# A broadcast row in the rounded type, and in another place: the first gate of a decoder layer on eight cores

**Trace summary.** How to read it: one execution, slowest core, us unless ns; L and a number is a source line. 1 busy time by engine, 2 the same in 40 slices (tenths; PEclk the granted TensorE clock), 3 DMA queues, 4 the chain that set the end, 5 groups by cost and what they waited for, 6 DMA issues and landing times.

```text
span 371.2 us, 4953 instructions; the slowest of 8 cores (368.4 to 371.2 us)
## 1 busy us (share of the span) xinstructions
PE 353.6 (95%) x1808; PEld 290.4 (78%) x1808; DVE 310.1 (84%) x400; ACT 216.8 (58%) x309; POOL 44.5 (12%) x35
## 2 busy tenths in 40 slices
PE   0999999999999999999999999999999999999993
PEld 0887777888888887899888888877877888888883
DVE  0558675889999999938999799789969998898885
ACT  1657243721013576756532398698389996987942
POOL 0102000077433920000000000020000000000000
PEclk9999999999999999999999999999999999999997
DMA  7999999723579999999599999979999999999921
GB/s 183 312 320 337 325 324 289 265 97 113 161 237 279 321 331 329 343 306 323 180 288 315 349 331 338 308 252 281 332 341 343 329 310 318 342 332 332 296 97 57
DMA packets 29052, 104.52 MB, mean 282 GB/s; under 512 B 3490, under 2 KB 3746, under 8 KB 28900
## 3 DMA queue, kind: packets, MB, share of 16 engines
q1 hardware_dynamic: 28228, 102.60, 85.0%
q0 software_dynamic: 368, 1.31, 1.1%
q10 hardware_dynamic: 432, 0.30, 0.3%
HBM read 103.67 MB, written 0.52 MB: 281 GB/s over the span
## 4 chain that ended last, share of the span: by engine, by line
PE 65%; issue 26%; DVE 3%; DMA 2%; POOL 1%; ACT 1%; POOLq 0%; ACTq 0%; DVEq 0%
PE bank L1262 18%; PE bank L1264 18%; PE bank L1263 18%; PE bank L1502 4%; PE bank L1286 3%; DMA vecs<-vec_in 2%; PE bank L1313 2%; DVE wsplit L809 2%; PE bank L1302 1%; DVE zt L809 1%; PE bank L1296 1%; PE bank L1514 1%; PE bank L1462 0%; POOL o_sq L489 0%; DVE z L1124 0%
## 5 line engine op out<-in xcount | busy, mean ns | idle before, releaser
L538 ACT ACTIVATE wsplit<-stage 128x1024 fp32r<-128x1024 f32 x51 | 53.0, 1061 | 49.5 <-DMA stage<-weights_in 34.3
L809 DVE TENSOR_TENSOR wsplit<-stage,wsplit 128x1024 fp32r<-128x1024 f32 x51 | 63.0, 1267 | 6.4 <-ACT wsplit L538 6.1
L1262 PE MATMUL bank<-xt,wsplit 128*128 128x512 f32 x128 | 51.4, 402 | 0.8 <-DVE xt L880 0.8
L1264 PE MATMUL bank<-xt,wsplit 128*128 128x512 f32 x128 | 49.9, 390 | 0.0
L1263 PE MATMUL bank<-xt,wsplit 128*128 128x512 f32 x128 | 49.9, 390 | 0.0
L809 DVE TENSOR_TENSOR wsplit<-mlp_stage,wsplit 128x1024 fp32r<-128x1024 f32 x31 | 35.8, 1216 | 0.8 <-ACT wsplit L538 0.8
L538 ACT ACTIVATE wsplit<-mlp_stage 128x1024 fp32r<-128x1024 f32 x31 | 31.3, 1058 | 2.2 <-PE bank L1264 1.8
L1262 PEld LDWEIGHTS bank<-xt,wsplit 128*128 128x128 f32 x128 | 24.0, 188 | 7.6 <-issue 1.8
L1264 PEld LDWEIGHTS bank<-xt,wsplit 128*128 128x128 f32 x128 | 24.0, 188 | 5.2
L809 DVE TENSOR_TENSOR wsplit<-rows_stage,wsplit 128x1024 fp32r<-128x1024 f32 x23 | 27.2, 1218 | 0.7
L1263 PEld LDWEIGHTS bank<-xt,wsplit 128*128 128x128 f32 x128 | 24.1, 188 | 4.4
(11 more groups left out here) (211 smaller groups left out, 761.6 us busy)
## 6 DMA issues: line engine op xcount, KB each, us to landing
stage<-weights_in SPq DMA_DIRECT2D x51, 512.0 KB, 14.1
mlp_stage<-weights_in SPq DMA_DIRECT2D x31, 512.0 KB, 17.9
stage<-mod_in SPq DMA_DIRECT2D x23, 512.0 KB, 13.2
rows_stage<-weights_in SPq DMA_DIRECT2D x23, 512.0 KB, 16.6
keys_stage<-mod_in SPq DMA_DIRECT2D x11, 512.0 KB, 14.1
zt_stage<-weights_in SPq DMA_DIRECT2D x11, 512.0 KB, 12.7
stage<-xtok_in SPq DMA_DIRECT2D x7, 512.0 KB, 14.0
x_stage<-weights_in SPq DMA_DIRECT2D x6, 512.0 KB, 11.4
```

The costliest lines, as they stand in the source:

```text
L538: act.activation(split_part(s, 0), staged_unit(p), ACT.Copy).then_inc(hi_made, 1)
L809: return v.tensor_tensor(into, value, high.bitcast(F32), ALU.subtract)
L1262: mm(into, stationary(0), moving(0), start=start, stop=False)
L1264: return mm(into, stationary(1), moving(0), start=False, stop=stop)
```

**Starting point.**

| | before |
|---|---|
| time, median of 3 runs | 372.16 us (371.88 to 373.9) |
| profiled execution, its own time | 372.95 us |
| span of its slowest core (of all: 368.4 to 371.2) | 371.2 us |
| TensorE matmuls busy | 353.6 us, 95% |
| VectorE busy | 310.1 us, 84% |
| ScalarE busy | 216.8 us, 58% |
| granted TensorE clock of the cores | 0.994 to 0.998 |
| mean rate from and to memory | 282 GB/s |

**Reference program.**

```python
sh1, sc1, gt1, sh2, sc2, gt2 = split(silu(c) @ ada_w + ada_b, 6)
h = rms_norm(x, norm_mix_g) * (1 + sc1) + sh1
q, k, v, g = split(h @ w_in, [1024, 2048, 4096])     # 4 heads; g has 2048 columns
q, k = rotate_pairs(q), rotate_pairs(k) / 16
o = rms_norm(retention(q, k, v))                     # decayed causal scores times v
x = x + (1 + gt1) * ((silu(g) * o) @ w_out)          # gt1: one row of 1024, for all tokens
h = rms_norm(x, norm_mlp_g) * (1 + sc2) + sh2
x = x + (1 + gt2) * (square(relu(h @ w1)) @ w2)
out = rms_norm(x, final_norm_g)
```

**Modification.** The row is treated like a unit of the ring: ScalarE rounds `gt1_sum` into a high part and VectorE makes the low part, both after the gate weights and before the first tile of x. TensorE no longer sums it in the middle of the first gate pair. It does so between the last transposed queries' read and the scores, with four matmuls by `ones_r` (fp32r): high and low part into bank 2, and the same into bank 3. ScalarE reads bank 2 behind the high parts of the first score set and bank 3 behind those of the second; the fifth and sixth score set, which write these banks, wait for it. The second gate's row stays as it was, with its semaphore counted from one.

```diff
--- before.py
+++ after.py
@@ -128,6 +128,8 @@
 
     released[slot] = p
 SPLIT_UNITS = [unit for unit in STREAM if unit[0] in ("w", "x")]
+GATE1_ROW = ("row", GT1)
+SPLIT_UNITS.insert(SPLIT_UNITS.index(("x", 0)), GATE1_ROW)
 SPLIT_INDEX = {unit: s for s, unit in enumerate(SPLIT_UNITS)}
 
 
@@ -324,7 +326,7 @@
         q_read, q_roped, qt_done, qt_read = sem("q_read"), sem("q_roped"), sem("qt_done"), sem("qt_read")
         row_done, row_read, mod_cols_done, mods2_done = sem("row_done"), sem("row_read"), sem("mod_cols_done"), sem("mods2_done")
         sc_done, sc_masked, sc_hi, sc_read = sem("sc_done"), sem("sc_masked"), sem("sc_hi"), sem("sc_read")
-        gated = sem("gated")
+        gated, gate1_read = sem("gated"), sem("gate1_read")
         low_paired, low_summed, low_joined = sem("low_paired"), sem("low_summed"), sem("low_joined")
         rowsum_done, rowsum_read = sem("rowsum_done"), sem("rowsum_read")
         u_done, sums_shifted, u_made, u_hi, u_read = sem("u_done"), sem("sums_shifted"), sem("u_made"), sem("u_hi"), sem("u_read")
@@ -640,16 +642,11 @@
             weights_hi(W_Q, 2)
             weights_hi(W_Q + 2, KT - 2)
 
-            def gate_row(n, banks, into):
-
-                act.wait_ge(row_done, n + 1)
-                for i in range(2):
-                    last = act.activation(into[:, half(i)], bank[banks[i]][:, :], ACT.Identity, bias=ones[:, 0:1])
-                last.then_inc(row_read, 1)
-
-            weights_hi(W_G, 8)
-            gate_row(0, (2, 3), gate1)
-            weights_hi(W_G + 8, 5)
+            def gate_half(i, b, into):
+
+                return act.activation(into[:, half(i)], bank[b][:, :], ACT.Identity, bias=ones[:, 0:1])
+
+            weights_hi(W_G, 13)
             for n in range(2):
                 act.wait_ge(qt_done, n + 1)
                 act.activation(qt[:, 4 * n:4 * n + 4, :], four(bank[(2, 3)[n]][:, :]), ACT.Copy).then_inc(qt_read, 1)
@@ -661,6 +658,10 @@
             silu_gate(0)
             silu_gate(1)
             weights_hi(W_G + 13, 3)
+            s = SPLIT_INDEX[GATE1_ROW]
+            act.wait_ge(mod_added, summed_through(("bias", GT1)))
+            act.wait_ge(unit_used, s - SPLIT_SLOTS + 1)
+            act.activation(split_part(s, 0), gt1_sum[:, :], ACT.Copy).then_inc(hi_made, 1)
             split_hi(("x", 0))
             split_hi(("x", 1))
             silu_gate(2)
@@ -690,6 +691,9 @@
 
             for n in range(8):
                 score_high(n)
+                if n < 2:
+                    act.wait_ge(unit_used, through(GATE1_ROW))
+                    gate_half(n, 2 + n, gate1).then_inc(gate1_read, 1)
             split_hi(("x", 2))
             act.wait_ge(rowsum_done, 1)
             act.activation(rowsum[:, :], bank[ROWSUM_BANK][:, :], ACT.Copy).then_inc(rowsum_read, 1)
@@ -785,7 +789,10 @@
                     if (i, kt) >= (0, 4):
                         split_hi(mlp_unit(i, kt))
                     if (i, kt) == (0, 5):
-                        gate_row(1, (5, 2), gate2)
+                        act.wait_ge(row_done, 1)
+                        for n, b in enumerate((5, 2)):
+                            last = gate_half(n, b, gate2)
+                        last.then_inc(row_read, 1)
                     if kt == 4 and i and MLP_ORDER[i - 1][0] == 1:
                         hidden(MLP_ORDER[i - 1][1])
                     if kt == 7 and i in TURNS:
@@ -1042,6 +1049,9 @@
                 mod_step(SH2, i, sh2_sum[:, :])
                 mod_step(GT2, i, gt2_sum[:, :])
 
+            s = SPLIT_INDEX[GATE1_ROW]
+            dve.wait_ge(hi_made, s + 1)
+            low(split_part(s, 1), gt1_sum[:, :], split_part(s, 0)).then_inc(split, 1)
             token_unit(0)
 
             def mask(h):
@@ -1157,7 +1167,7 @@
             weights_lo(W_MLP, 2)
 
 
-            dve.wait_ge(row_read, 1)
+            dve.wait_ge(gate1_read, 2)
             dve.wait_ge(late_in, 16)
             for n in range(2):
                 if n == 0:
@@ -1215,7 +1225,7 @@
                         hidden_low(TURNS[i])
 
 
-            dve.wait_ge(row_read, 2)
+            dve.wait_ge(row_read, 1)
             dve.wait_ge(unit_used, through(mlp_unit(len(MLP_ORDER) - 1, KT - 5)))
             early = bank[Y2_BANKS[1]][:, :]
             v.tensor_tensor(early, early, gate2[:, half(1)], ALU.mult).then_inc(y2_gated, 1)
@@ -1476,14 +1486,9 @@
                 pe.wait_ge(k_read, 6 + pair)
                 for kt in range(KT):
                     token_rows(("w", W_G + pair * KT + kt), GATE_BANKS[2 * pair:2 * pair + 2], own_h(kt), kt == 0, kt == KT - 1)
-                    if pair == 0 and kt == 3:
-
-                        pe.wait_ge(k_read, 8)
-                        pe.wait_ge(mod_added, summed_through(("bias", GT1)))
-                        mod_row(gt1_sum, (2, 3))
                 if pair == 0:
 
-                    pe.wait_ge(row_read, 1)
+                    pe.wait_ge(k_read, 8)
                     pe.wait_ge(q_roped, 2)
                     for j in range(2 * HEADS):
                         last = nc.tensor.transpose(bank[(2, 3)[j // 4]][:, chunk(j % 4)], qrot[:, chunk(j)], ident[:, :])
@@ -1492,19 +1497,26 @@
 
 
             pe.wait_ge(qt_read, 2)
+            pe.wait_ge(ones_r_done, 1)
+            wait_split(GATE1_ROW)
+            for x in range(2):
+                for i in range(2):
+                    last = mm(bank[2 + i][:, :], ones_r[:, :], unit_cols(GATE1_ROW, half(i))(x), start=x == 0, stop=x == 1)
+            last.then_inc(unit_used, 1)
+
             pe.wait_ge(roped, 2 * HEADS)
             for n, (h, b) in enumerate(SCORE_SETS):
                 if n in (0, 6):
 
                     pe.wait_ge(gated, 2 if n == 0 else HEADS)
+                if n in (4, 5):
+                    pe.wait_ge(gate1_read, n - 3)
                 for i in range(4):
                     for a in range(2):
                         last = mm(bank[SCORE_BANKS[n]][:, chunk(i)], krot[:, h, a, chunk(4 * b + i)], qt[:, 2 * h + a, :],
                                   start=a == 0, stop=a == 1)
                 last.then_inc(sc_done, 1)
 
-
-            pe.wait_ge(ones_r_done, 1)
             def row_sums(part):
 
                 pe.wait_ge(sc_hi, 4 * part + 4)
@@ -1614,7 +1626,7 @@
                         pe.wait_ge(hid_read, 2 * (b - 1) + n + 1)
                     else:
 
-                        pe.wait_ge(row_read, 2)
+                        pe.wait_ge(row_read, 1)
                     for i in range(4):
                         last = nc.tensor.transpose(bank[HID_T_BANKS[n]][:, chunk(i)], hid[:, chunk(4 * n + i)], ident[:, :])
                     last.then_inc(hid_turned, 1)
```

**After the run.** The kernel needs nearly the same time, 0.26% more.

| | before | after |
|---|---|---|
| time, median of 21 runs each | 372.38 us | 373.36 us |
| ratio, 95% interval | | 1.0026, 1.002 to 1.0033 |
| span of the slowest core, profiled execution | 371.2 us | 372.5 us |
| TensorE, VectorE, ScalarE busy in it | 353.6, 310.1, 216.8 us | 354.0, 311.2, 218.2 us |

The change makes the kernel slower by 0.26%, about 1.0 us. The forecast was 373.0 us, from 371.7 to 373.9 us.

What follows compares the result with a forecast made beforehand. The prediction took TensorE to bound the kernel where the change acts, with VectorE nearly as busy. Its sum was 372.16 + 0.93 - about 0.1 = 373.0 us, with a range of 371.7 to 373.9 us.

Steps and rivals of the forecast that it cites:

- The old row saves nothing by leaving: Middle of first gate pair: removing the 1.72 us row saves almost nothing, since TensorE then waits for VectorE until 146.7 us.
- The new row costs its own time: Between second gate pair and scores: four matmuls in the rounded type add 0.93 us, with TensorE the limit.
- The added work is hidden: Around the first scores: VectorE's 1.2 us fits 3.77 us idle before the first mask, ScalarE's 0.6 us fits 0.66 us.
- The small term: At the old row's place, where TensorE waited 0.19 us for VectorE's low part: about 0.1 us taken off the sum.
- The other side: Ahead of the low part after the query rotation: VectorE moves forward, the full 1.72 - 0.93 us comes through, giving 371.4 us.

**Why the prediction was right.**

The kernel went from 372.38 to 373.36 us, ratio 1.0026 (1.002 to 1.0033), because the float32 row was free where it stood and the row in the rounded type is not free where it stands now. The forecast was 373.0 us with a range of 371.7 to 373.9 us.

- **The old row saves nothing by leaving.** The forecast said so although the chain of waits gave the row 1.72 us: TensorE waited 0.19 us right behind it, and VectorE had no idle time ahead of the low part that TensorE waited for. That holds: from 126 to 158 us VectorE's timeline shows no idle time on the cores read. After the change the same load waits 1.79 us for VectorE and an earlier one 0.30 us, and the products of queries and gates take 34.8 us against 34.7 us. With the row's matmuls taken out of the kernel before and none put in elsewhere, it took 0.9997 of its time (0.9988 to 1.0006); 1.72 us less would be 0.995. The Trainium skill says in "Perfetto Trace Analysis", Optimization Strategies, that when the matmul engine idles one should work on the engines that block the critical path. By that rule, the trace agrees: the wait of 1.79 us went when VectorE's order was changed, and it arose when TensorE's work was cut.
- **The new row costs its own time.** The forecast took 0.93 us from the four row-sum matmuls of the same shape, and TensorE as the limit at the new place. The scores start 0.93 us behind the row's first load, and the time rose by 1.0 us. The stage from the first query product to the scores went from 35.1 to 36.1 us, and what follows stayed at 211.4 and 211.5 us. The old float32 row in the new place cost 1.5 us (ratio 1.004, 1.0028 to 1.0052), without the high and low part and without a slot, which shows that the place costs. Two products in float32 take 1.72 us and four in fp32r 0.93 us. The Trainium skill states in "FP8 and Floating Point Precision", TensorE Precision Notes, that true FP32 takes four passes through the array; the trace is near that, with 0.86 us for one float32 product of 512 columns and 0.23 us for one in fp32r, a factor of 3.7.
- **The added work is hidden.** The forecast put VectorE's new low part into its idle time before the first mask, and ScalarE's new half rows between the score sets. VectorE's low part of 1.21 us is done 2.9 us before it is read, and VectorE still waits 3.60 us at the first mask. ScalarE's half row took 0.71 us and not the 0.6 us of the forecast, more than the 0.66 us of the gap. The next score set started in time all the same: 2.05 us behind the first mask, as before. With the four late matmuls cut to a small one, and all added parts kept, the stage was 35.4 us, of which that matmul took 0.24 us.
- **The small term missed.** The forecast took 0.1 us off for the old wait of 0.19 us. Nothing of it is seen: if TensorE waits for VectorE either way, it goes on at the same moment, and so it did, about 22.1 us after the first query product in both kernels. The sum gave 0.8 us, and 1.0 us was measured; the interval of the ratio reaches from 0.7 to 1.2 us and doesn't separate the two. The other 0.2 us between the forecast of 373.0 us and the measured 373.36 us is its base: the kernel before took 372.16 us in 3 runs and 372.38 us in 21.
- **The other side didn't come.** The forecast named 371.4 us for the case that ScalarE, freed from its wait of 3.3 us for the row, lets VectorE start earlier. ScalarE did run ahead, with its next high part at 140.16 us in place of 144.08 us, but VectorE was busy for 7.96 of 8.00 us, against 7.97 us before, with work already at hand.

That VectorE's order holds TensorE there is shown by one swap in the order of VectorE's work: with the eighth gate unit's low part made before the second query rotation and not after it, the changed kernel took 0.9989 of the time before (0.9979 to 0.9999), and its stage 35.1 us. The same swap in the kernel before took 0.9997 (0.9988 to 1.0005). Whether the changed kernel with the swap is really faster than the kernel before with the swap is left open: the intervals overlap. In the profiled executions the two stages, 35.1 and 35.0 us, are level, for with the swap the products are 0.9 us shorter without the old row (33.7 against 34.6 us), and the new row costs 0.93 us.

**What to carry to other kernels.**

A matmul on the chain of waits need not be worth its time: look at what TensorE waits for next. If a short wait for another engine follows, and that engine is busy without a gap up to that point, the work in front of the wait is filler and its removal turns into a longer wait. Moving such filler to a stretch that TensorE alone limits makes it dear, even if it has been made cheaper on the way: here 1.72 us of filler became 0.93 us of cost. The order on the other engine has to change first; here that took back the loss, and a gain beyond it was not shown.

**What had not been expected of the hardware.**

With the float32 row directly ahead of the scores, their first two weight loads each stood idle for 0.24 us and came 0.42 us apart, where the pace of the others is 14.26 / 127 = 0.11 us. It is the pace of the float32 matmuls ahead of them (1.72 us for four), carried on over the change of type. The kernel before shows the same at its old row: the first two loads of the gate products behind it start at 142.29 and 142.72 us, each after 0.24 us of idle time, and the next ones come 0.23 us apart. What causes it is open. The loads in the timeline of the kernel with the float32 row ahead of the scores:

```profile
160.10 0.19 PEld L1506 LDWEIGHTS bank<-qt,krot 128*128 128x128 f32 x1 [0.24 <-issue]
160.52 14.26 PEld L1506 LDWEIGHTS bank<-qt,krot 128*128 128x128 f32 x127 [0.24 <-issue]
```

A duration on ScalarE runs past the start of the next instruction. Before the change two half rows, read one behind the other, start at 142.92 us and show 1.27 us together, yet the next instruction starts at 144.08 us, 0.11 us before their end. One alone shows 0.71 us after the change, and it fitted a gap of 0.66 us without delay.
